# The order of work at the seams between the sublayers of a two-layer decoder step

### What does this kernel compute?

```
def rmsnorm(x, g):
    xf = x.astype(jnp.float32)
    y = xf * lax.rsqrt(jnp.mean(xf * xf, axis=-1, keepdims=True) + EPS)
    return (y * g.astype(jnp.float32)).astype(x.dtype)
...
def conv_ffn(h, buf, w_gate, w_up, conv_w, conv_b, w_down):
    T = h.shape[1]
    u = h @ w_gate
    upad = jnp.concatenate([buf.astype(u.dtype), u], axis=1)
    c = conv_b + sum(conv_w[j] * upad[:, j:j + T] for j in range(CONV_W))
    y = (jax.nn.gelu(c) * (h @ w_up)) @ w_down
    return y, upad[:, -(CONV_W - 1):]
...
    for l in range(DEPTH):
        h = rmsnorm(x, p['norm_mix_pre'][l])
...
        x = x + rmsnorm(mix, p['norm_mix_post'][l])
        h = rmsnorm(x, p['norm_ffn_pre'][l])
        f, buf = conv_ffn(h, conv_s0[l], p['ffn_w_gate'][l], p['ffn_w_up'][l], p['ffn_conv_w'][l],
                          p['ffn_conv_b'][l], p['ffn_w_down'][l])
        x = x + rmsnorm(f, p['norm_ffn_post'][l])
```

### What does the change do?

In the last two tiles of the two output projections (`last_two_tiles`), both tiles' first halves are computed, and then both second halves; before, only the last tile was cut so. `last_two_squares` orders ScalarE's squares and residual copies to match, and the last sum of squares moves behind the second chunk of the direct tiles (`last_sum`). The first two tiles of each FFN, and the two of the latent projection, leave PSUM unscaled and are scaled by rstd later in SBUF (`scale_values`, `scaled`). The sums of pairs of squares go into the buffers of `ssq` and `rstd_x` (`pair_sum`) instead of the squares' own, and the matmul of the last pair stands ahead of the last direct chunk. At the end of the kernel all normed and added results are handled by halves, with eight stores for each half, and some of the last products lie in PSUM.

```diff
+        FIRST_ORDER = (0, 1, 2, 5, 3, 6, 7, 4)
+        SECOND_ORDER = (0, 5, 1, 6, 2, 7, 3, 4)
+        POOL_1ST, POOL_2ND = DC - 3, DC - 3
...
+        pair_sum = [flat(ssq[:]), flat(rstd_x[:])]
...
-            for c_ in range(DC):
-                before = sum(k < c_ for k in DVE_LAST)
-                if c_ in DVE_LAST:
-                    sp_.wait_ge(xv_done, len(DVE_LAST) + before)
+            for c_ in FIRST_ORDER:
+                if c_ < POOL_1ST:
+                    sp_.wait_ge(h_x, last_t + c_ + 1)
                 else:
-                    sp_.wait_ge(x_done, 3 * DC + c_ - before + 1)
-                sp_.dma_start(io["y_t"][:, c_, :], x[:, c_, :]).then_inc(y_out, 16)
+                    sp_.wait_ge(xv_done, c_ - POOL_1ST + 1)
+                sp_.dma_start(io["y_t"][:, c_, first], x[:, c_, first]).then_inc(y_out, 16)
+            for c_ in SECOND_ORDER:
+                if c_ < POOL_2ND:
+                    sp_.wait_ge(x_done, 3 * DC + c_ + 1)
+                else:
+                    sp_.wait_ge(xv_done, DC - POOL_1ST + c_ - POOL_2ND + 1)
+                sp_.dma_start(io["y_t"][:, c_, second], x[:, c_, second]).then_inc(y_out, 16)
             sp_.wait_ge(cb_out, 32)
-            sp_.wait_ge(y_out, 16 * (DC + 2))
+            sp_.wait_ge(y_out, 16 * (2 * DC + 2))
...
-                act.wait_ge(sq_used, SQ_BASE[n] + SQ_LEN[n])
+                if n in BY_PAIR:
+                    act.wait_ge(stat_ps, sums_before(n) + 4)
+                else:
+                    act.wait_ge(sq_used, SQ_BASE[n] + SQ_LEN[n])
...
+            def last_two_squares(n, t, gain):
+
+
+                i = SQ_BASE[n] + SQ_LEN[n] - 1
+                for m in range(2):
+                    act.wait_ge(sq_used, i - 2 + m)
+                    act.wait_ge(h_tile, first_halves(n) + m + 1)
+                    fn(sq[:, (i - 1 + m) % 2, first], lin[:, 2 * ((t + m) % 2), 0:HALF], ACT.Square).then_inc(h_sq, 1)
+                act.wait_ge(h_sum, halved(n))
+                fn(rstd_y[:, 0, :], px[:, 0, 0:HALF], ACT.Ln, scale=1.0 / D, bias=col("eps")).then_inc(h_rstd, 1)
+                act.wait_ge(h_rstd, 2 * halved(n) - 1)
+                fn(rstd_p[:, 0, :], rstd_y[:, 0, :], ACT.Exp, scale=-0.5).then_inc(h_rstd, 1)
+                for m in range(2):
+                    s_, done = tile_signal[t + m]
+                    act.wait_ge(s_, done)
+                    fn(sq[:, (i - 1 + m) % 2, second], lin[:, 2 * ((t + m) % 2) + 1, 0:HALF], ACT.Square).then_inc(sq_done, 1)
+                    for ch in range(AHEAD[n]) if m == 0 else ():
+                        act.wait_ge(h_x, ahead_before(n) + ch + 1)
+                        fn(direct_x[n][:, ch, first], x[:, ch, first], ACT.Copy, scale=col(gain[0], gain[1] + ch)).then_inc(h_f, 1)
                 act.wait_ge(sq_used, i + 1)
...
-                for m in range(DC - 1):
+                for m in range(DC - 2):
                     split_hi(p0 + m + 2)
                     act.wait_ge(evac, t0 + m + 1)
                     square(SQ_BASE[n] + m, y_mix[:, m, :])
-                last_squares(n, t0 + DC - 1, gain)
+                last_two_squares(n, t0 + DC - 2, gain)
...
+                    if ch == DC - 2 and panel_ is not None:
+                        split_hi(panel_)
                     act.wait_ge(x_done, DC * event + ch + 1)
                     split_x(direct_x[n], ch, col(gain[0], gain[1] + ch), rest(ch, AHEAD[n]))
                     square(i0 + ch, x[:, ch, :])
...
-                    if ch == 2:
+                    if ch == 3:
                         rstd(n_stat, D, rstd_x, rstd_p)
-                    if ch == 5:
-                        split_hi(pa + 3)
+                split_hi(pa + 3)
...
+            last_bank = lambda ch, half: (lin[:, 2 * ((T_END - 2) % 2) + ch - 5, 0:HALF] if ch < DC - 1 else px[:, half, 0:HALF])
+
+            def norm_last(ch, half):
+
+
+                tok = (first, second)[half]
+                return v.scalar_tensor_tensor(out=y_ffn[:, ch, tok] if ch < 5 else last_bank(ch, half), in0=y_ffn[:, ch, tok],
+                                              scalar=col("ffn_post", DC + ch), in1=rstd_p[:, half, :], op0=ALU.mult, op1=ALU.mult)
+
+            def add_last(ch, half):
+
+                tok = (first, second)[half]
+                return v.tensor_tensor(x[:, ch, tok], x[:, ch, tok], last_bank(ch, half), ALU.add)
...
-                    if m == DC - 1:
-                        half_input(n, y_mix, y_gain)
-                        dve.wait_ge(sq_done, SQ_BASE[n] + DC)
+                    if m >= DC - 2:
+                        half_input(n, y_mix, y_gain, (2 * (m - DC + 2),))
+                        dve.wait_ge(sq_done, SQ_BASE[n] + m + 1)
                     leave(t0 + m, y_mix[:, m, :])
-                    if m < DC - 1:
+                    if m < DC - 2:
                         add_square(SQ_BASE[n] + m, m == 0, n)
...
-                        i = i0 + ch
+                        i, m = i0 + ch, ch // 2
                         dve.wait_ge(sq_done, i + 1)
-                        v.tensor_tensor(sq[:, i % 2, :], sq[:, (i - 1) % 2, :], sq[:, i % 2, :], ALU.add).then_inc(sq_used, 1)
+                        dve.wait_ge(stat_ps, sums_before(n + 1) + max(m - 1, 0))
+                        v.tensor_tensor(pair_sum[m % 2], sq[:, (i - 1) % 2, :], sq[:, i % 2, :], ALU.add).then_inc(sq_used, 2)
...
+                        v.tensor_copy(u[:, 2:2 + HALF], lin[:, b0, 0:HALF]).then_inc(v_step, step.up())
+                        v.tensor_copy(u[:, 2 + HALF:2 + SEQ], lin[:, b0 + 1, 0:SEQ - HALF]).then_inc(v_step, step.up())
+                        v.tensor_copy(u_new, by_sample(lin[:, b0 + 1, SEQ - HALF:HALF], TS)).then_inc(evac, 1)
+                        return
...
+                def scale_values():
+
+
+                    dve.wait_ge(op_h, OPS + 1 if layer else 1)
+                    dve.wait_ge(evac, ta + 1)
+                    step.wait()
+                    v.tensor_tensor(u[:, 2:2 + HALF], u[:, 2:2 + HALF], rstd_p[:, 0, :], ALU.mult).then_inc(v_step, step.up())
+                    v.tensor_tensor(u[:, 2 + HALF:2 + SEQ], u[:, 2 + HALF:2 + SEQ], rstd_p[:, 1, 0:SEQ - HALF], ALU.mult).then_inc(v_step, step.up())
+                    v.tensor_tensor(u_new, u_new, by_sample(rstd_p[:, 1, SEQ - HALF:HALF], TS), ALU.mult).then_inc(scaled, 1)
...
+                        dve.wait_ge(gelu_done, f0 + 1)
+                        dve.wait_ge(evac, t + 1)
+                        v.tensor_tensor(a[:, 0, 0:SEQ], a[:, 0, 0:SEQ], gl[:, 0:SEQ], ALU.mult).then_inc(v_step, step.up())
+                        new_ = by_sample(a[:, 0, SEQ:NT], TS)
+                        v.tensor_tensor(new_, new_, gl_new, ALU.mult).then_inc(scaled, 1)
+                        return
...
+                input_parts(range(3))
                 plain_values(0)
+                leave(ta + 1, a[:, 0, :])
+                scale_values()
                 input_parts(range(3, DC))
                 normed_input(0)
                 plain_conv(0)
+                dve.wait_ge(rstd_done, n_stat + 1)
...
+                if ch == 1:
+                    leave(T_M1, ckf[:, 0, :])
+                    leave(T_M1 + 1, ckf[:, 1, :])
+                if ch in (2, 3):
+                    r = ch - 2
                     dve.wait_ge(rstd_done, 5)
-                    leave(T_M1, ckf[:, 0, :], rstd_x)
+                    dve.wait_ge(evac, T_M1 + r + 1)
+                    v.tensor_tensor(ckf[:, r, :], ckf[:, r, :], flat(rstd_x[:]), ALU.mult).then_inc(scaled, 1)
                 split_x_lo(xs_h, xs_l, ch, col("mix_pre", DC + ch), 4 * DC + ch + 1)
-                if ch == 3:
-                    leave(T_M1 + 1, ckf[:, 1, :], rstd_x)
...
-            for ch in DVE_LAST[:-1]:
+            last_copy = lambda half: v.tensor_copy(y_ffn[:, DC - 1, (first, second)[half]], lin[:, 2 * ((T_END - 1) % 2) + half, 0:HALF])
+            dve.wait_ge(h_sq, first_halves(9) + 1)
+            last_copy(0).then_inc(evac, 1)
+            dve.wait_ge(h_rstd, 2 * halved(9))
+            dve.wait_ge(evac, T_END)
+            for ch in range(DC):
+                norm_last(ch, 0).then_inc(h_t, 1)
+            for ch in range(POOL_1ST, DC):
                 dve.wait_ge(h_t, last_t + ch + 1)
-                v.tensor_tensor(x[:, ch, first], x[:, ch, first], y_ffn[:, ch, first], ALU.add).then_inc(xv_done, 1)
+                add_last(ch, 0).then_inc(xv_done, 1)
+            dve.wait_ge(sq_done, SQ_BASE[9] + DC)
+            last_copy(1).then_inc(evac, 1)
             dve.wait_ge(rstd_done, 10)
-            dve.wait_ge(evac, T_END)
-            for ch in range(DC + 1):
-                if ch < DC:
-                    norm_last(ch, rest(ch, AHEAD_LAST)).then_inc(t_done, 1)
-                if ch - 1 in DVE_LAST:
-                    dve.wait_ge(t_done, 3 * DC + ch)
-                    tok = rest(ch - 1, AHEAD_LAST)
```

(125 more changed lines are left out.)

61 lines of the change are left out of this document (31 added, 30 removed).

### What did one profiled run look like?

One profiled execution on the slowest core, in us unless ns is written; L12 is line 12 of the kernel. 1 busy time (PEld: TensorE's weight loads), 2 busy tenths in 40 slices (PEclk: granted clock), 3 DMA queues, 4 the chain that ended last, 5 costly groups with the idle time before them and its releaser, 6 DMA issues.

```text
span 1504.8 us, 31033 instructions
## 1 busy us (share of the span) xinstructions
PE 1437.5 (96%) x11148; PEld 1312.4 (87%) x11148; DVE 919.8 (61%) x1494; ACT 677.5 (45%) x1279; POOL 572.4 (38%) x555
## 2 busy tenths in 40 slices
PE   6999999989999999999999999998989999999997
PEld 6999999879999999997886566665979999999997
DVE  4642447589999992226466744443569999995223
ACT  5333345365666672216313444443264666665211
POOL 2433113225555554331230044431314555554333
PEclk9999999999999999999999999999999999999999
DMA  4242322302323322222321099980302232222221
GB/s 162 71 141 84 120 78 99 103 25 103 112 87 108 105 93 101 93 90 82 97 84 32 2 281 285 284 255 29 113 19 98 85 111 94 101 75 98 95 90 71
DMA packets 55562, 160.19 MB, mean 106 GB/s; under 512 B 7505, under 2 KB 25426, under 8 KB 54178
## 3 DMA queue, kind: packets, MB, share of 16 engines
q1 hardware_dynamic: 49314, 137.82, 27.2%
q0 software_dynamic: 6144, 20.98, 4.5%
HBM read 150.72 MB, written 8.05 MB: 106 GB/s over the span
## 4 chain that ended last, share of the span: by engine, by line
PE 66%; issue 17%; DVE 9%; POOL 4%; ACT 3%; POOLq 0%; ACTq 0%; DVEq 0%
PE lin L2128 25%; PE lin L2462 22%; PE lin L2661 4%; PE lin L2183 3%; POOL w_l L702 3%; PE px L2738 2%; PE px L2702 2%; PE px L2649 1%; PE px L2234 1%; PE px L2706 1%; POOL w_l L697 1%; PE px L2669 1%; DVE xq_l L1709 1%; PE lin L2615 1%; DVE xn L1682 1%
## 5 line engine op out<-in xcount | busy, mean ns | idle before, releaser
L702 POOL TENSOR_TENSOR w_l<-w_raw,w_h 128x1024 fp32r<-128x1024 f32 (+1 forms) x62 | 176.7, 2849 | 338.7 <-ACT w_h L817 214.1
L2128 PE MATMUL lin<-xg_h,w_h 128*128 128x272 f32 x848 | 193.5, 304 | 28.8 <-DVE xg_l L1381 11.9
L2128 PE MATMUL lin<-xg_h,w_l 128*128 128x272 f32 x848 | 184.2, 293 | 0.0
L2128 PE MATMUL lin<-xg_l,w_h 128*128 128x272 f32 x848 | 184.1, 293 | 0.0
L2128 PEld LDWEIGHTS lin<-xg_h,w_h 128*128 128x128 f32 x848 | 139.2, 194 | 36.8 <-issue 29.5
L2462 PE MATMUL lin<-xq_h,wq_r 128*128 128x272 f32 x864 | 170.1, 289 | 1.2 <-ACT part L1072 1.1
L2462 PE MATMUL lin<-xq_h,w_h 128*128 128x272 f32 x576 | 166.4, 289 | 0.2
L2462 PE MATMUL lin<-xq_h,w_l 128*128 128x272 f32 x576 | 166.2, 288 | 0.0
L2462 PE MATMUL lin<-xq_l,w_h 128*128 128x272 f32 x576 | 165.5, 287 | 0.0
L817 ACT ACTIVATE w_h<-w_raw 128x1024 fp32r<-128x1024 f32 (+2 forms) x71 | 77.2, 1089 | 187.4 <-PE lin L2128 159.0
L2128 PE MATMUL lin<-a_h,w_h 128*128 128x272 f32 x704 | 154.4, 291 | 2.4 <-POOL w_l L702 2.4
(11 more groups left out here) (377 smaller groups left out, 3248.1 us busy)
## 6 DMA issues: line engine op xcount, KB each, us to landing
wq_raw<-w SPq DMA_DIRECT2D x38, 1024.0 KB, 4.9
w_raw<-w SPq DMA_DIRECT2D x61, 512.0 KB, 3.5
w_raw<-w SPq DMA_DIRECT2D x30, 704.0 KB, 4.1
pages<-cache SPq DMA_DIRECT2D x128, 160.0 KB, 3.7
pages<-cache POOLq DMA_DIRECT2D x128, 160.0 KB, 3.8
St<-state SPq DMA_DIRECT2D x4, 1024.0 KB, 6.1
gla_s<-St SPq DMA_DIRECT2D x4, 1024.0 KB, 3.9
w_raw<-w SPq DMA_DIRECT2D x4, 576.0 KB, 3.9
```

Of the source, the lines that this page charges most:

```text
L702: g.tensor_tensor(w_l[:, p % 2, 0:n], w_raw[:, p % 2, 0:n], w_h[:, p % 2, 0:n].bitcast(F32), ALU.subtract).then_inc(w_lo, 1)
L2128: last = mm(lin[:, 2 * out_set + half, 0:HALF], w[:, slot, (w0 + k) * P:(w0 + k + 1) * P], (v[ch] if isinstance(v, list) else v[:, ch, :]) ...
```

### What were the times without the change?

| what | value |
|---|---|
| time, median of 3 (range) | 1503.49 us (1503.41 to 1506.51) |
| profiled execution, its own time | 1506.49 us |
| its span in the trace | 1504.8 us |
| TensorE matmul busy | 1437.5 us, 96% |
| TensorE weight load busy | 1312.4 us, 87% |
| VectorE busy | 919.8 us, 61% |
| ScalarE busy | 677.5 us, 45% |
| GpSimd busy | 572.4 us, 38% |
| mean granted TensorE clock | 0.988 |

### Faster or slower?

The edit hardly moved the run time (-0.34%).

| | before | after |
|---|---|---|
| time, median of 7 | 1504.24 us (1503.41 to 1506.51) | 1499.66 us (1498.09 to 1500.73) |
| ratio | | 0.9966 (0.9956 to 0.9976) |
| profiled execution, its own time | 1506.49 us | 1499.74 us |
| its span | 1504.8 us | 1498.1 us |
| mean granted clock | 0.988 | 0.992 |

A forecast was written before the change was run, and what follows sets the result against it. TensorE was taken to bound the kernel almost everywhere, with waits at three seams and the tail. Gains of 8 (both FFNs), 2.5 (latent projection) and 0.5 us (tail) made 11: 1503.5 - 11 = 1492.5 us, range 1484 to 1500.

The forecast's parts named there:

- the FFN's start: Start of each FFN: unscaled copies and an earlier statistic let TensorE resume earlier; about 4 us carried through, 8 us for both.
- extra-work term: VectorE at each FFN's start: two copies and three scalings for one scaled read, about 1.8 us more work.
- The end of the output projection: End of a mix sublayer: late last-panel weights cost 1.2 us, eating 0.9 us gained; second half's rstd about 0.9 us earlier.
- The latent projection: At the latent projection: the 2.34 us wait for the scaled ckf falls away; 2.5 us gained with the shorter chain of squares.
- The tail: End of the kernel: halves of the output leave earlier, gaining 0.5 us.
- the way to the other side: FFN starts: VectorE's extra work and late weights turn 4 us gain into 2 us loss, about 1507 us; slower's chance 0.06.

### Why was the prediction wrong?

**The measured outcome and its main cause.** The change took 4.6 us off a kernel of 1504.2 us (ratio 0.9966, 0.9956 to 0.9976), where 11 us were forecast. The main cause of the small gain is one of its own parts: the first two tiles of each FFN, copied unscaled out of PSUM and scaled later. With that part alone undone the kernel took 1490.0 us, 9.6 us less than the whole change. The rest of the change brings 14 us, and this part gives two thirds of them back.

**The step that failed** is the one on the FFN's start: VectorE starts 5.5 us earlier, loses 1.8 us to extra work, and about 4 us reach the rest of the FFN, 8 us for both. The first links were nearly right. Counted from VectorE's copy of the sixth tile of the output projection ahead of each FFN, so that a shift between the traces drops out, VectorE read the first tile 4.7 us earlier at each FFN, needed 1.35 us longer up to the second gate tile, and had it 3.35 us earlier. TensorE started the fifth weight panel of each FFN 3.4 us earlier. The last link was missed: TensorE, restarted early and then idle for 5.17 us ahead of that panel, had half its clock for the next 4 us (granted clock 0.50), and the 96 matmuls behind the wait took 14.42 us instead of 12.35. At the second FFN they took 15.03. So 1.3 and 0.7 us were left of the 4 and 4. The prediction had no term for the granted clock, neither for this fall nor for those that the change removed. The Trainium skill, in "TensorE: Matmul & The Clock Gate", section "Why this matters for your kernels", advises to keep idle gaps between bursts of matmuls short, since the clock falls back to its lower level; the trace agrees for this wait, and in the kernel before the clock fell behind waits of 2.3 to 3.1 us already.

**The gain was put down to the wrong part.** The prediction said that TensorE restarts early because of unscaled copies and an earlier statistic, and took both as one. The earlier statistic does most of it: with scaled tiles TensorE restarts at 314.02, against 312.74 unscaled and 318.03 before the change. For those 1.3 us VectorE pays 3.6 us: it needs 15.69 us from the first tile to the second gate tile, and 12.09 with scaled tiles. About 1.5 us are the extra instructions, near the 1.8 forecast. The other 2.1 us are a collision: shifted by the copies and scalings, five operations that make the input's low parts (`xg_l`) ran beside a subtraction on GpSimd and took 5.68 us instead of 3.56. With the scalings moved behind them, and that subtraction made ahead of GpSimd's copies so that it still began at the same moment, they took 3.56 us again, and the kernel 1497.3 us. What the unscaled tiles cost adds up: counted from the sixth tile, the second gate tile comes 2.45 us later at each FFN than with scaled tiles, and the slow clock adds 2.07 and 2.68 us, 9.65 us in all against 9.64 by the medians.

**That VectorE and GpSimd hold each other up** is shown twice. In the run where GpSimd made the awaited fifth panel earlier, a product on VectorE with both inputs in SBUF took 2.38 us (325.32 to 327.70) beside GpSimd's subtraction (325.12 to 327.65), against 0.19 us alone, and the time was unchanged (1500.3 us against 1499.7). The Trainium skill, in "SBUF — State Buffer", section "Who interferes with whom", says that a VectorE instruction with two SBUF inputs contends with a GpSimd instruction that reads SBUF, and that the order of issue decides which of the two blocks. The traces agree: the product began 0.2 us behind the subtraction and ended with it. In the run with scaled tiles a later product of 128x272 elements with one input in PSUM took 0.42 us at 330.77 beside a subtraction of GpSimd (330.45 to 333.12), and 0.43 us at 320.93 with GpSimd idle. The prediction's extra-work term counted instructions and left out which engine they would meet.

**The end of the output projection** was right in its parts: the last panel's weights were charged at 1.2 us and cost 0.94 us, and the second half's rstd was expected 0.9 us earlier; its Ln came 1.7 us earlier in the trace, 1.1 us after taking off that the trace of after runs 0.6 us ahead there. With only the last tile cut by halves the time was 1501.3 us, 1.65 us more with overlapping intervals, and the FFN seams were 0.3 and 0.0 us longer.

**The latent projection** was forecast at 2.5 us and gave 3.9. The wait of 2.34 us for the scaled tile is gone. The rest is again the clock: behind that wait the granted clock was 0.60 before the change, and the 32 matmuls took 9.26 us; now it is 1.00 and they take 7.57 us. The reason named, the unscaled copy, is not what the gain hangs on: with scaled tiles there the stage is only 0.5 us longer, and with the old sums of squares and unscaled tiles it is 0.8 us longer. Either part seems to hide most of the same wait; no run leaves out both.

**The tail** was forecast at 0.5 us and gave 0.2. The stores go out by halves, but the chain of sum, Ln, Exp and eight products behind the last matmul stays.

**The range and the way to the other side.** The time of 1499.66 us lies within 1484 to 1500, near its upper edge. The slower case was priced at a loss of 2 us per FFN, by VectorE's extra work and by late weights of the last panel and the first gate panel. Its sum is off: with 3 us gained at the latent projection and in the tail, that loss gives 1504.5 us and not 1507. VectorE's work and the last panel's 0.94 us were there; the first gate panel was in time, and the late one was the fifth of the FFN, which the prediction did not name.

**What is open.** The rest of the change, without the unscaled FFN tiles, brings 14.2 us. Undoing the pair sums in it cost 5.5 us; the two-tile order and the unscaled latent tiles bring at most 1.7 and 1.3 us by the medians, and 0.3 and 0.5 us by the stages. That leaves 5.7 us or more for what was not run alone, and the traces show where it lies. At the latent projection 2.5 of the 3.8 us gained stay whichever of the two parts is undone. At each FFN, with the old sums and scaled tiles, VectorE needs 12.1 us from the first tile to the second gate tile, against 14.3 before the change: there, two `xg_l` operations took 3.07 us at 320.58 beside GpSimd's subtraction at 319.99, behind an idle time of 0.57 us for `xg_h`, and after the change all five take 3.56 us and the subtraction comes behind nearly all of them. That points to the new place of the fourth panel's high part, which sets when this subtraction starts. The last sum among the direct matmuls was not run alone either.

### What carries over to other kernels?

When a wait of the limiting engine is removed, ask where it stops next and for how long: here a restart 1.3 us earlier, into a wait of 5.2 us, was worth less than the later one with no wait above 1.7 us, because the clock was lost as well. Before moving work from a PSUM read into SBUF, look at what GpSimd does at that moment, and count the collision with the instructions. Run the parts of a composite change one by one: here one of them cost 9.6 us and hid in a net gain of 4.6.

### What did the runs show of the hardware?

The granted clock stayed at full speed after waits of TensorE of 0.94, 1.25, 1.55, 1.57 and 1.63 us. It fell to its lower level after 3.80, 4.78 and 5.17 us in kernels with unscaled FFN tiles (0.61, 0.50 and 0.50 in the 4 us behind), and in the kernel before after 2.34, 2.35, 2.43 and 3.08 us (0.57 to 0.60 in windows of 2 and 4 us behind). There two matmuls of 128x272 took 0.66 us, and at full speed 0.41 us.

A VectorE instruction of 0.19 us took 2.38 us when a GpSimd subtraction of 2.53 us was under way. In the other order GpSimd seems to wait: in the kernel with scaled FFN tiles its subtraction was recorded with 3.03 us from 316.62, where the five VectorE operations ended at 317.39, against 2.38 us in the kernel before, where it had begun ahead of them.
